# Token shift mixed while projection tiles leave PSUM, low-rank products and decay sums placed between value units, key norms in three pieces

### What does this kernel compute?

```python
z = h @ w_in                                   # 1024 -> 2848 columns
za = jax.nn.gelu(z[..., :2 * A_WIDTH])         # gMLP half
...
zb = z[..., 2 * A_WIDTH:]
zb_prev = jnp.concatenate([shift_prev.astype(zb.dtype), zb[:, :-1]], axis=1)
new_shift = zb[:, -1:]
zs = (zb + (zb_prev - zb) * rwkv_mu).astype(f32)          # token shift
r, k, v = zs[..., :o1], zs[..., o1:o2], zs[..., o2:o3]
wd, ad, gd = zs[..., o3:o4], zs[..., o4:o5], zs[..., o5:]
w_log = -jax.nn.softplus(-(rwkv_w0 + jnp.tanh(wd) @ rwkv_w2)) - 0.5
decay = jnp.exp(-jnp.exp(w_log))
a = jax.nn.sigmoid(rwkv_a0 + ad @ rwkv_a2)                # low-rank products
kk = heads(k * rwkv_k_k)
kk = kk * lax.rsqrt(jnp.maximum(jnp.sum(kk * kk, axis=-1, keepdims=True), 1e-24))  # key norm
k = k * (1.0 + (a - 1.0) * rwkv_k_a)
new_state, o = rwkv7_scan(rwkv_state.astype(f32), rh, heads(decay), kh, vh, kk, heads(a))
```

### What does the change do?

- The units are reordered: gMLP, low-rank inputs, last gate rows, k, r, v.
- Each tile of the shifted columns goes from PSUM to one of three row buffers, scaled by the rms factor. ScalarE writes it times (1 - mu) into `z`, and VectorE adds mu times the row moved by one token. The shift on GpSimd and the later shift on VectorE are gone.
- After the first three v units TensorE runs eight of the 24 low-rank products each, and ScalarE their sigmoids; VectorE makes the decay sums after the second and third v unit, in place. The state's last shift row is kept aside and turned inside the scan's first chunk.
- The key norms and the factors that hang on them are made in pieces of 128, 512 and 392 tokens. The first is made before the scan, the two others inside the scan's first two rounds.
- The decay before a token is read from the same array as the decay after it, moved by one column, so one exponential and one subtraction per chunk are gone.

Pure relocations of buffers and changed semaphore counts are left out, and so are removed blocks that the listing above shows.

```diff
+        mix_row = [at("mix_row0", [P, T], arena_z + 7 * ROW), at("mix_row1", [P, T], arena_z + 3 * ROW),
+                   at("mix_row2", [P, T], arena_t)]
+        aux = at("aux", [P, 20], take(80))
+        nkk = at("nkk", [P, 4, T], arena_h)
+        bonus = at("bonus", [P, 4, T], arena_h + 4 * ROW)
+        bvec = at("bvec", [P, 4, T], arena_z + 8 * ROW)
+        cum = at("cum", [P, 4, T], arena_z + 12 * ROW)
+        sg = cum
...
-        win_b = phase("win_b", 8, 8, lambda s, i: (w_in, (2 * i + s + 8) * P), h_hi, h_lo)
         win_c = phase("win_c", 2, 8, lambda s, i: (w_in, (2 * i + s + 20) * P), h_hi, h_lo)
         win_d = phase("win_d", 1, 8, lambda s, i: (w_in, 22 * P), h_hi, h_lo, width=NB - 14 * P)
+        win_k = phase("win_k", 4, 8, lambda s, i: (w_in, (2 * i + s + 12) * P), h_hi, h_lo)
+        win_r = phase("win_r", 4, 8, lambda s, i: (w_in, (2 * i + s + 8) * P), h_hi, h_lo)
         win_e = phase("win_e", 4, 8, lambda s, i: (w_in, (2 * i + s + 16) * P), h_hi, h_lo)
-        win = [win_a, win_b, win_c, win_d, win_e]
-        WIN_Z = (8, 16, 4, 6, 0)
+        win = [win_a, win_c, win_d, win_k, win_r, win_e]
+        WIN_Z = (8, 4, 6, 20, 16, 0)
+        MIX0 = (None, 0, 2, 3, 7, 11)
...
+                def one(i, s, st, t, count, z0=z0, q0=q0, w=w):
+                    q, zi = q0 + 2 * i + s, z0 + 2 * i + s
+                    row, mu = mix_buffer(q), v_col("rwkv_mu", mu_index(zi))[0:w]
+                    def shifted(t):
+                        dve.wait_ge(S("z_own"), 3 * q + t + 1)
+                        a, b = max(TOK[t][0], 1), min(TOK[t][0] + 344, SEQ)
+                        m = nc.vector.scalar_tensor_tensor(
+                            out=z[0:w, zi, a:b], in0=row[0:w, a - 1:b - 1], scalar=mu, in1=z[0:w, zi, a:b],
+                            op0=ALU.mult, op1=ALU.add)
+                        if t == 2:
+                            if q == 0:
+                                shift_vector(dve)
+                            m = nc.vector.scalar_tensor_tensor(
+                                out=z[0:w, zi, SEQ:T], in0=shiftT[0:w, mu_index(zi), :], scalar=mu,
+                                in1=z[0:w, zi, SEQ:T], op0=ALU.mult, op1=ALU.add)
+                        m.then_inc(S("shifted"), 1)
                     dve.wait_ge(mm[st], count)
...
+                    nc.vector.tensor_tensor(row[0:w, tslice(t)], bank[3 * st + t][0:w, 0:344],
+                                            rstd[0:w, t, :], ALU.mult).then_inc(evac[st], 1)
+                    if t > 0:
+                        shifted(t - 1)
+                    if t == 2:
+                        shifted(2)
+                def done(ph, u, n):
+                    if n is not None:
+                        gmlp_vector(dve, n)
+                    if ph is win_e and u in (1, 2):
+                        cum_vector(dve, u - 1)
+                each_tile(dve, ph, one, unit_done(ph, done))
...
+        def z_scalar(act):
+            gmlp_scalar(act)
+            for ph, z0, q0 in zip(win[1:], WIN_Z[1:], MIX0[1:]):
+                w = ph["width"]
+                def one(i, s, st, t, count, z0=z0, q0=q0, w=w):
+                    q, zi = q0 + 2 * i + s, z0 + 2 * i + s
+                    row, j = mix_buffer(q), mu_index(zi)
+                    act.wait_ge(evac[st], count)
+                    if t == 2:
+                        nc.scalar.activation(raw9[0:w, j, :], row[0:w, SEQ - 1:T], ACT.Copy)
+                    nc.scalar.activation(z[0:w, zi, tslice(t)], row[0:w, tslice(t)], ACT.Copy,
+                                         scale=aux[0:w, j:j + 1]).then_inc(S("z_own"), 1)
+                def done(ph, u, n):
+                    if n is not None:
+                        gmlp_sqrt(act, n)
+                    if ph is win_d:
+                        act.wait_ge(S("shifted"), 3)
+                        nc.scalar.activation(z[0:64, 4, :], z[0:64, 4, :], ACT.Tanh).then_inc(S("tanh"), 1)
+                    if ph is win_e:
+                        if u == 0:
+                            act.wait_ge(S("gmix"), 10)
+                            act.dma_start(lora_w[0:64, 0, :], A["rwkv_w2"][0]).then_inc(S("lora_in"), 16)
+                            act.dma_start(lora_w[64:128, 1, :], A["rwkv_a2"][0]).then_inc(S("lora_in"), 16)
+                            act.dma_start(y_save, z[:, 8:12, :]).then_inc(S("ya_stored"), 16)
+                        if u < 3:
+                            lora_scalar(act, 8 * u, 8 * u + 8)
+                each_tile(act, ph, one, unit_done(ph, done))
...
+        def shift_in_tensor(pe):
             pe.wait_ge(S("gwT"), 2)
+            pe.wait_ge(S("prep_in"), 16)
             for j in range(NBT):
-                m = nc.tensor.transpose(bank[4 + j // 4][0:NS + 1, (j % 4) * P:(j % 4) * P + pw(j)],
-                                        z[0:pw(j), ZB[j], SEQ - 1:T], ident[0:pw(j), 0:pw(j)])
+                m = nc.tensor.transpose(bank[7][0:pw(j), j * NS:(j + 1) * NS],
+                                        shift_in[:, j * P:j * P + pw(j)], ident[0:NS, 0:NS])
+            m.then_inc(S("shift_t"), 1)
+        def shift_vector(dve):
+            dve.wait_ge(S("shift_t"), 1)
+            nc.vector.tensor_copy(shiftT[:, 0:NBT - 1, :],
+                                  bank[7][:, 0:(NBT - 1) * NS].rearrange("p (k t) -> p k t", t=NS))\
+                .then_inc(S("shift_v"), 1)
+            nc.vector.tensor_copy(shiftT[0:32, NBT - 1, :], bank[7][0:32, (NBT - 1) * NS:NBT * NS])\
+                .then_inc(S("shift_v"), 1)
+            dve.wait_ge(S("shift_v"), 2)
...
+        def shift_out_tensor(pe):
+            pe.wait_ge(S("kmax"), 12)
+            for j in range(NBT):
+                m = nc.tensor.transpose(bank[j // 4][0:NS + 1, (j % 4) * P:(j % 4) * P + pw(j)],
+                                        raw9[0:pw(j), j, :], ident[0:pw(j), 0:pw(j)])
                 if j % 4 == 3 or j == NBT - 1:
                     m.then_inc(S("shift_t"), 1)
...
+        def lora_tensor(pe, m0, m1):
             pe.wait_ge(S("lora_in"), 32)
-            pe.wait_ge(S("shift_a"), 5)
-            for m in range(24):
+            pe.wait_ge(S("tanh"), 1)
+            for m in range(m0, m1):
                 which, ht, t = m // 12, m % 12 // 3, m % 3
-                pe.wait_ge(S("lora_ev"), max(m - 7, 0))
-                nc.tensor.matmul(bank[m % 8][:, 0:344], lora_w[:, which, ht * P:(ht + 1) * P],
+                pe.wait_ge(S("lora_ev"), max(m - 1, 0))
+                nc.tensor.matmul(bank[6 + m % 2][:, 0:344], lora_w[:, which, ht * P:(ht + 1) * P],
                                  z[:, 4, tslice(t)], start=True, stop=True).then_inc(S("lora"), 1)
...
+        def lora_scalar(act, m0, m1):
+            for m in range(m0, m1):
...
+                dst, b = ((cum, "rwkv_w0"), (bvec, "rwkv_a0"))[which]
+                nc.scalar.activation(dst[:, ht, tslice(t)], bank[6 + m % 2][:, 0:344], ACT.Sigmoid,
                                      bias=v_col(b, ht)).then_inc(S("lora_ev"), 1)
-            act.wait_ge(S("kmax"), 12)
-            nc.scalar.activation(diff[:, 4:8, :], diff[:, 4:8, :], ACT.Ln, scale=float(2 ** 20))\
+        def cum_vector(dve, half):
+            dve.wait_ge(S("lora_ev"), 6 * half + 6)
+            inside = cst[:, C_EYE + 1:C_EYE + 4, :].rearrange("p a t -> p (a t)")
+            for ht in (2 * half, 2 * half + 1):
+                for a, b in ((0, 384), (384, 768), (768, SEQ)):
+                    c = cum[:, ht, a:b]
+                    link(nc.vector.tensor_tensor_scan(c, inside[:, 0:b - a], c, 0.0, ALU.mult, ALU.add), False)
...
+        PIECES = [(0, 128), (128, 640), (640, T)]
+        def key_bank(j, ht):
+            return bank[4 * (j % 2) + ht]
+        def square_scalar(act, j):
+            c = slice(*PIECES[j])
+            if j == 0:
+                win_done(act)
+                act.wait_ge(S("shifted"), 45)
+            for ht in range(4):
+                nc.scalar.activation(nkk[:, ht, c], z[:, 20 + ht, c], ACT.Square,
+                                     scale=v_col("rwkv_k_k", ht)).then_inc(S("ksq"), 1)
+        def ksum_tensor(pe, j):
+            c = slice(*PIECES[j])
+            if j == 0:
+                win_done(pe)
+            pe.wait_ge(S("kmax"), 4 * max(j - 1, 0))
+            for ht in range(4):
+                pe.wait_ge(S("ksq"), 4 * j + ht + 1)
+                nc.tensor.matmul(key_bank(j, ht)[:, 0:c.stop - c.start], cst[:, C_BLK, :], nkk[:, ht, c],
+                                 start=True, stop=True).then_inc(S("ksum"), 1)
+        def kmax_vector(dve, j):
+            c = slice(*PIECES[j])
+            for ht in range(4):
+                dve.wait_ge(S("ksum"), 4 * j + ht + 1)
+                nc.vector.tensor_scalar(nkk[:, ht, c], key_bank(j, ht)[:, 0:c.stop - c.start],
+                                        float(HN), 1e-24, ALU.mult, ALU.max).then_inc(S("kmax"), 1)
+        def root_scalar(act, j0, j1):
```

(157 more changed lines are left out.)

175 lines of the change are left out of this document (27 added, 148 removed).

### Where does the old version spend its time?

The page is one execution under the profiler, slowest core; times in us unless marked ns, Lnnn a source line. Parts: engine busy times, 40 slices in busy tenths (PEclk is TensorE's granted clock), DMA queues, the critical chain, the costliest instruction groups (busy, mean ns, idle before and its releaser), DMA issues.

```text
span 2817.0 us, 50518 instructions
## 1 busy us (share of the span) xinstructions
PE 2635.1 (94%) x20619; PEld 2517.9 (89%) x20619; DVE 1086.4 (39%) x1784; ACT 484.3 (17%) x970; POOL 1167.6 (41%) x901
## 2 busy tenths in 40 slices
PE   5999999999999996499996989978999999999998
PEld 5999999999999994499962989866999999999997
DVE  6331233123542427855536531352543213321333
ACT  4110011001211003233332231022211001100112
POOL 3444444444444336532213545102444444444442
PEclk8999999999999998799985999989999999999999
DMA  3111111111132120000011333223111111111111
GB/s 113 45 46 48 45 48 45 49 45 47 43 109 64 36 64 2 2 3 3 3 72 37 108 91 105 79 98 105 56 42 48 45 49 45 48 45 49 45 41 72
DMA packets 220704, 150.55 MB, mean 53 GB/s; under 512 B 10832, under 2 KB 211114, under 8 KB 219947
## 3 DMA queue, kind: packets, MB, share of 16 engines
q1 hardware_dynamic: 217850, 135.11, 16.0%
q10 hardware_dynamic: 2256, 13.71, 1.3%
q0 software_dynamic: 480, 0.05, 0.0%
HBM read 134.80 MB, written 14.04 MB: 53 GB/s over the span
## 4 chain that ended last, share of the span: by engine, by line
PE 90%; DVE 6%; ACT 2%; issue 1%; DMA 0%; POOL 0%; SPq 0%; DVEq 0%; ACTq 0%; POOLq 0%
PE bank L378 25%; PE bank L380 25%; PE bank L379 25%; PE bank L991 1%; PE bank L963 1%; PE bank L1720 1%; PE bank L978 1%; PE bank L1689 1%; PE bank L1753 1%; PE bank L1006 1%; PE bank L1010 1%; PE bank L1031 1%; PE bank L1042 1%; DVE z L835 1%; PE bank L1033 1%
## 5 line engine op out<-in xcount | busy, mean ns | idle before, releaser
L351 POOL TENSOR_TENSOR w_hi<-raw,cst 128x512 fp32r<-128x512 f32 x366 | 464.6, 1269 | 1230.5 <-PE bank L380 1052.3
L378 PE MATMUL bank<-h_hi,w_lo 128*128 128x344 f32 x2856 | 914.1, 320 | 8.9 <-issue 7.5
L380 PE MATMUL bank<-h_hi,w_hi 128*128 128x344 f32 x2856 | 912.6, 320 | 0.0
L379 PE MATMUL bank<-h_lo,w_hi 128*128 128x344 f32 x2856 | 912.0, 319 | 0.0
L378 PEld LDWEIGHTS bank<-h_hi,w_lo 128*128 128x128 f32 x2856 | 535.5, 188 | 10.9 <-issue 9.2
L356 POOL TENSOR_TENSOR w_lo<-raw,w_hi 128x512 fp32r<-128x512 f32 (+1 forms) x398 | 514.4, 1293 | 64.5 <-ACT w_hi L348 34.8
L380 PEld LDWEIGHTS bank<-h_hi,w_hi 128*128 128x128 f32 x2856 | 535.7, 188 | 1.2
L379 PEld LDWEIGHTS bank<-h_lo,w_hi 128*128 128x128 f32 x2856 | 534.6, 187 | 1.4
L380 PE MATMUL bank<-hid_hi,w_hi 128*128 128x344 f32 x1056 | 337.3, 319 | 0.0
L378 PE MATMUL bank<-hid_hi,w_lo 128*128 128x344 f32 x1056 | 337.2, 319 | 0.0
L379 PE MATMUL bank<-hid_lo,w_hi 128*128 128x344 f32 x1056 | 337.1, 319 | 0.0
(11 more groups left out here) (314 smaller groups left out, 3131.3 us busy)
## 6 DMA issues: line engine op xcount, KB each, us to landing
raw<-in_ffn_gate SPq DMA_DIRECT2D x88, 256.0 KB, 2.9
raw<-in_ffn_up SPq DMA_DIRECT2D x88, 256.0 KB, 2.9
raw<-in_ffn_down SPq DMA_DIRECT2D x80, 256.0 KB, 2.8
raw<-in_w_in SPq DMA_DIRECT2D x44, 256.0 KB, 2.8
cache<-in_cache_mem_k SPq DMA_DIRECT2D x8, 1024.0 KB, 4.9
cache<-in_cache_mem_v SPq DMA_DIRECT2D x8, 1024.0 KB, 4.9
x_save<-x ACTq DMA_DIRECT2D x1, 4128.0 KB, 12.7
x<-x_save ACTq DMA_DIRECT2D x8, 516.0 KB, 6.7
```

Of the source, the lines that this page charges most:

```text
L351: nc.gpsimd.tensor_tensor(w_hi[part], raw[part], cst[:, C_ONE:C_ONE + 1, 0:ph["width"]].to_broadcast([P, nk, ph["width"]]), ALU.mult)\
L378: nc.tensor.matmul(out, b, hi, start=first, stop=False)
L379: nc.tensor.matmul(out, a, lo, start=False, stop=False)
L380: m = nc.tensor.matmul(out, a, hi, start=False, stop=last)
```

### What were the times without the change?

| | |
|---|---|
| median of 3 runs | 2819.7 us |
| the profiled execution's own time | 2818.83 us |
| its span | 2817.0 us |
| mean granted TensorE clock | 0.96 |
| PE / PEld busy | 2635.1 us (94%) / 2517.9 us (89%) |
| VectorE / ScalarE / GpSimd busy | 1086.4 (39%) / 484.3 (17%) / 1167.6 (41%) us |

### Faster or slower?

The edit saved 1.1% of the run time.

The kernel after takes 2790.26 us (median of 4 runs, 2788.96 to 2790.38) against 2821.0 us for the kernel before (median of 4 runs). The ratio is 0.9892, 95% interval [0.9879, 0.9904]. The medians differ by 30.7 us; the profiled span went from 2817.0 to 2788.1 us, 28.9 us less. The forecast was 2781 us, 39 us less.

A forecast was written before the change was run, and what follows sets the result against it. TensorE was taken to bound the projection and the scan, with VectorE busy in the 92 us between. Saving 74 us, less 21 in the projection and 14 in the scan, gave 39 us less: 2781 us, between 2768 and 2799.

The forecast's parts named there:

- The 92 us become one chain of 18 us: Between projection and scan: the 92 us stretch goes, one short chain of 18 us replaces it, saving 74 us.
- the rate of 1.16 ns an element: Chain before the scan: VectorE's assumed time per element, with 0.88 ns on ScalarE, behind the 18 us.
- 14 us of products, 4 us for their weights, 3 us for the rest: TensorE in the projection: 24 low-rank products, waiting for weights, state transposes and two-bank ring add 21 us together.
- The 0.57 us of the forecast: Projection: time assumed for each of 24 low-rank products on TensorE, giving 14 us.
- the ring and the transposes: Projection: the state's transposes and a ring of two banks cost TensorE 3 us.
- The shifts and sums fit under the units: Projection: decay sums, 13.2 us, and shifts cost nothing, as VectorE had 142 of 213 us free.
- the strongest way to end slower: Mix on eviction: 15 shifted units each stall TensorE 3 us, scan pieces their full 25; adds 60, about 2841 us.
- 14 us come back in the scan: Scan: root, factors for 512 and 392 tokens and shift rows, less 3 us for dropped work, add 14 us.
- The root of 904 tokens before the first value copy: Scan, before the first chunk's value copy: about 9 us with its tables, of which half was slack.
- The two blocks of factors: Scan, between inverse steps: factors for 512 and 392 tokens, some 9 and 7 us of VectorE, counted as 10 us.
- 13.2 us for the decay sums: Projection: the decay sums' time on VectorE, taken to cost nothing because VectorE had time free.

### Why was the prediction right in direction and 9 us too optimistic?

**What decided the outcome.** Before, 91.7 us lay between the last product of the projection and the first chunk of the scan, in which VectorE was busy for 86.6 us and TensorE was idle for 57. After, they are 20.2 us. With the low-rank products and the norms both put back, so that only the mix on eviction, the new order, GpSimd's release and the dropped exponential remain, the span is 2793.4 us: 23.6 of the 28.9 us come from that part. Splitting the norms adds 12 us to the gain. Placing the products between the value units takes 7 us away from it: with the products put back behind the units the kernel took 2782.75 us, with everything as changed 2790.26.

**"The 92 us become one chain of 18 us" was nearly right.** It measured 20.2 us, so 71.5 us were saved and not 74. The timeline shows three things that the rate of 1.16 ns an element leaves out; no run separates them. The first root stands on ScalarE behind the squares of all three pieces, and VectorE clamps the sums of all three, until 1111.15 us, before it makes the first factors. A factor instruction on 128 columns took 0.29 us, where 1.16 ns an element gives 0.15. And two of the first four products of the factors took 1.14 and 1.13 us instead of 0.34, 1.6 us more in all, beside two mask instructions of GpSimd that ran from 1111.38 to 1113.63 us:

```profile
1111.06 2.71 DVE L916 SCALAR_TENSOR_TENSOR nkk<-z,aux,nkk 128x128 f32<-128x128 f32 x4
```

**"14 us of products, 4 us for their weights, 3 us for the rest" was too small by 4 us.** The projection ended 25.3 us later. With the low-rank products, their sigmoids and the decay sums put back behind the units it ended 23.7 us sooner than that, so 23.7 us are theirs. These are TensorE's first two groups of eight products:

```profile
1044.93 7.20 PE L844 MATMUL bank<-z,lora_w 128*128 128x344 f32 x16 [3.94 <-DMA lora_w<-in_rwkv_a]
...
1063.27 1.32 PE L844 MATMUL bank<-z,lora_w 128*128 128x344 f32 x4
1065.19 4.45 PE L844 MATMUL bank<-z,lora_w 128*128 128x344 f32 x12 [0.60 <-ACT cum L854]
```

The 14 us are right, but by luck. A product leaves two records in the trace, and at the full clock one record follows the other every 0.29 us, so 24 products take 13.9 us. The 0.57 us of the forecast was the mean duration of one record, which overlaps its neighbours and was in part taken at the lower clock. The wait for the weights was 3.9 us, as forecast. Behind that wait the granted clock was 0.50, which is 1.2 instead of 2.4 GHz, from 1044.9 to 1048.3 us, and there the records follow each other every 0.57 us: about 1.7 us, which the forecast did not have. The stops in the ring of two banks, whose products start only when ScalarE has emptied the bank before the last one, add up to 3.7 us in the timeline. That leaves 0.5 of the 23.7 us untraced. The other 1.6 us of the 25.3 are there without the products too; the 15 transposes of the state's shift rows, which now stand in the projection, took 1.1 of them. The forecast had 3 us for the ring and the transposes together.

**"The shifts and sums fit under the units" was right.** VectorE was busy for 128 of 238 us in the projection, against 71 of 213 before, and no wait of TensorE in it names VectorE. So the case that the forecast gave as the strongest way to end slower, in which every shifted unit stalls TensorE by 3 us, did not come. Its time of 2841 us was also added up too high: the forecast already held 4.5 us of the root, which leaves 55 us to add and not 60.

**"14 us come back in the scan" was close in sum (17.4) and wrong in its parts.** The root of 904 tokens before the first value copy was put at half of 9 us; TensorE waited for that copy for 0.7 us, because the root ran while VectorE still made the first factors. The two blocks of factors were put at 16 us of VectorE's time, of which 10 would cost TensorE. They took 11.1 and 9.2 us, and the two chunks that hold them grew by 10.3 and 6.2 us. This term was too small, in two ways. First, one instruction in each block was stretched beside GpSimd, from 0.74 to 1.79 us and from 0.42 to 1.32 us. Second, how much of a block hides depends on the chunk. In chunk 0 VectorE's block stands ahead of the next inverse step, and TensorE, which has no state steps of an earlier chunk to run yet, waits for 9.0 us:

```profile
1132.64 3.78 DVE L916 SCALAR_TENSOR_TENSOR nkk<-z,aux,nkk 128x512 f32<-128x512 f32 x4
...
1141.45 2.29 DVE L925 SCALAR_TENSOR_TENSOR bvec<-nkk,bvec 128x2048 f32<-128x2048 f32 x1
1143.77 0.75 DVE L1341 TENSOR_TENSOR Ti<-Ti,bank 128x256 f32<-128x256 f32 x2
```

In chunk 2 more than half of the block hides, and the wait for the same step is 3.8 us (waits view, 1153 to 1420 us):

```profile
PE bank L1020 <- DVE Ti L1341: 3.8, 1, 3.8
```

The chunk still grew by 6.2 us. At the end of this wait the granted clock fell to 0.50, from 1219.0 to 1225.8 us, in which TensorE was busy for 6.0 us; I put the rest of the loss down to that, which no run shows alone.

With the same factors made chunk by chunk in parts of about a microsecond between the steps, the kernel took 2775.86 us, and the wait for the inverse step fell from 9.0 to 0.9 us. Most of the loss, 14.5 of 17.4 us, was therefore one of placement.

**The step that was not asked.** The forecast charged the products to TensorE in the projection and credited the whole stretch behind it, and so never compared the change with the same change without them. In the stretch of before TensorE had 57 of 92 us free, and in the projection none. Work of TensorE moved from the first to the second is paid in full, and it gives back only what the chain behind it gets shorter: here 23.7 us were paid and 15.7 us came back. Of the 23.7 us, 3.9 were the wait for the weights and about 1.7 the lower clock behind it. Had the weights been loaded earlier, some 18 us would have been paid, still more than came back; that is an estimate from these figures, and no run loads them earlier.

**Sharing was missed as a cause.** The forecast read the durations of VectorE as its own, such as 13.2 us for the decay sums, which took 8.9 us with GpSimd's work cut. With GpSimd's shift instructions cut to 8 columns, which leaves the shift of the other columns out, the kernel before took 2789.03 us, as little as the kernel after, with VectorE's code unchanged and its busy time in the stretch 31.1 us shorter. How much of the 23.6 us of the mix comes from releasing GpSimd and how much from VectorE's own work that moved was not separated: with only the mix and the order changed the stretch is 64.0 us and VectorE is busy for 39.6 of them, with only GpSimd's work cut it is 61.0 us and VectorE is busy for 55.5. In the first, VectorE is no longer what fills the stretch: it waits 10.0 us for ScalarE's sigmoids alone.

### What carries over to other kernels?

Before moving work under a stretch, ask which engine it belongs to: work of the engine that bounds the stretch is no filler, and only the others' work is free there. Work put into a tight chain of steps between engines should be cut to the size of the idle time between two steps; here the scan took 17.4 us more than before with the factors in two blocks, and 2.9 us more with them in parts of about a microsecond. When VectorE's instructions take twice what their shape takes elsewhere in the trace, look at what GpSimd does beside them before counting instructions.

### What did the runs show of the hardware?

VectorE and GpSimd hold each other up in this kernel, and in the pairs below the one that starts second waits. This is the timeline of the kernel before just behind the projection:

```profile
1077.63 4.42 DVE L829 TENSOR_TENSOR diff<-z 128x4092 f32<-128x4092 f32 x1
1077.67 6.13 POOL L811 TENSOR_TENSOR diff_p<-z 128x1023 f32<-128x1023 f32 x1 [24.44 <-DVE shiftT L798]
1081.96 1.86 DVE L831 TENSOR_SCALAR diff<-z 128x4 f32<-128x4 f32 x1
```

VectorE's subtraction of two operands in SBUF keeps its 4.4 us with or without GpSimd's work. GpSimd's instruction that came 40 ns later lasts until 1083.8 us, and behind the subtraction a VectorE instruction on 4 elements takes 1.86 us, until the same 1083.8 us. And this is the same place with GpSimd's instruction cut to 8 columns:

```profile
1078.33 4.42 DVE L829 TENSOR_TENSOR diff<-z 128x4092 f32<-128x4092 f32 x1
1078.37 4.44 POOL L811 TENSOR_TENSOR diff_p<-z 128x8 f32<-128x8 f32 x1 [24.44 <-DVE shiftT L798]
1082.67 0.17 DVE L831 TENSOR_SCALAR diff<-z 128x4 f32<-128x4 f32 x1
```

GpSimd's small instruction still took 4.44 us beside the long subtraction, and VectorE's small one 0.17. So here each waited for the end of the other's instruction. VectorE's eviction from PSUM, one operand and one constant, was untouched although GpSimd worked beside it in the kernel before: 497 and 501 ns. The Trainium skill, SBUF — State Buffer, "SBUF: two separate sides", describes the shared port pair as "an exclusive lock, not a bandwidth split", taken for a whole instruction by VectorE when it runs in a 2-port mode, or when it has two SBUF inputs and GpSimd's instruction reads SBUF. The trace agrees, with the 6.13, the 4.44 and the 1.86 us above.
